# Latent attention: key tiles copied by VectorE into three rotating buffers, and values computed as tokens by features

## What was changed

The 8 value tiles leave the pipeline, which now has 20 steps. Values are computed directly as tokens by features: the latent's 128 tokens are the stationary side, and two weight tiles of 256 x 512 (four heads each) the moving side, so that 12 value rows of 128 tokens x 512 features come out, each of six matmuls of 512 columns, with no transposes. Rows 0 and 1 are computed beside the last key's sum, rows 2 to 5 after it, and rows 6 to 11 between the first and the second pair of score blocks. ScalarE copies the even rows and VectorE the odd rows from PSUM to the arena.

For keys, VectorE copies tile n from PSUM into one of three buffers in turn (`T[:, 2]`, `T[:, 3]`, `SQSUM`) and multiplies tile n-2 by its root after that copy, where before it multiplied tile n-1. ScalarE squares VectorE's copy instead of PSUM, and copies keys no more. Query tiles are left as they are. The parts left out below rename tile numbers, choose PSUM banks by them, and declare semaphores.

```diff
...
     t += [(3, P, lambda g, c=h * 192: columns(g["mla_w_uq"][0], c)) for h in range(8)]
-    t += [(2, P, lambda g, c=h * 256 + o: columns(g["mla_w_ukv"][0], c)) for o in (0, 128) for h in range(8)]
+    t += [(2, P, lambda g, c=h * 256: columns(g["mla_w_ukv"][0], c)) for h in range(8)]
+    t += [(8, P, lambda g, u=u: value_columns(g["mla_w_ukv"][0], u)) for u in range(2)]
     t += [(8, P, lambda g, c=m * P: columns(g["mla_w_out"][0], c)) for m in range(8)]
...
     return t
+def value_columns(w, u):
+    return np.concatenate([columns(w, h * 256 + 128) for h in range(4 * u, 4 * u + 4)], axis=1)
...
                dst=MK0 + h * NT) for h in range(8)]
-    s += [dict(kind="turn", latent="kv", k=2, dmas=1, segs=ALL, dst=MV0 + h * P, pitch=D) for h in range(8)]
     return s
...
+        FIRST_KEY, LAST_KEY = 12, 19
+        def key_buffer(n):
+            return (T[:, 2, :], T[:, 3, :], SQSUM[:, :])[n % 3]
+        def value_bank(i):
+            return PS[:, (2, 3, 0, 1)[i % 4], :]
+        def value_ready(i):
+            return (sems["lin_done"], V_T + 1 + i // 6) if i % 6 == 5 else (sems["v_done"], i + int(i < 5))
+        def value_rows(i):
+            return f_(MV0 + i % 6 * D + i // 6 * NX, NX)
         def down_latent(m):
             return f_(LC0 + (m * NX if m < 3 else 3 * NX + (m - 3) * NT), NX if m < 3 else NT)
         def down_shift(m):
             return ST[:, 48 + 2 * m:50 + 2 * m]
         MLA_ROPES, ROPES, ROPE_LAG = 5, 13, 4
-        MLA_TAILS = 28
+        MLA_TAILS = 20
         KPE_TURNED = f_(8448, NX)
...
-            def pipeline(specs, lin):
+            def pipeline(specs, lin, beside):
                 tail = Tail()
                 for n in range(len(specs) + 1):
                     if n < len(specs):
                         lin(n, specs[n])
+                    else:
+                        beside()
                     if n >= 1:
...
                     pe.wait_ge(sems["rs_made"], ROOTS_AHEAD + 2)
-            pipeline(specs, lin)
-            pe.wait_ge(*C.at("tail_sum", on="tail_made"))
-            pe.wait_ge(sems["rope_made"], MLA_ROPES)
-            pe.wait_ge(*C.at("free_a"))
+            def value_row(i):
+                t = C.n["lin_done"]
+                if i % 6 == 0:
+                    pe.wait_ge(sems["w_lo"], t + 1)
+                if i < 4:
+                    pe.wait_ge(*C.at("free_a", lag=int(i < 2)))
+                else:
+                    pe.wait_ge(sems["v_odd" if i % 2 else "v_even"], i // 2 - 1)
+                a = CN0 + i % 6 * P
+                for k in range(2):
+                    w = slice(k * NX, (k + 1) * NX)
+                    rows_hi, rows_lo = r_(a + k * NT, P), r_(a + 1536 + k * NT, P)
+                    mm(value_bank(i), rows_hi, w_hi(t)[:, w], start=(k == 0), stop=False)
+                    mm(value_bank(i), rows_lo, w_hi(t)[:, w], start=False, stop=False)
+                    last = mm(value_bank(i), rows_hi, w_lo(t)[:, w], start=False, stop=(k == 1))
+                last.then_inc(*C.out("lin_done" if i % 6 == 5 else "v_done"))
+            def first_values():
+                value_row(0)
+                value_row(1)
+            pipeline(specs, lin, first_values)
             VM = AF[:, MV0:MV0 + 6 * D].rearrange("p (t v) -> p t v", v=D)
...
+            for i in range(2, 6):
+                value_row(i)
+            pe.wait_ge(*C.at("tail_sum", on="tail_made"))
+            pe.wait_ge(sems["rope_made"], MLA_ROPES)
             plain(0)
             plain(1)
             rotated(0)
+            for i in range(6, 12):
+                value_row(i)
             for p in range(18):
                 for s in (2 * p, 2 * p + 1):
+                    if s == 2:
+                        pe.wait_ge(*C.next("v_even", 6))
+                        pe.wait_ge(*C.next("v_odd", 6))
                     if 2 <= s < 34:
...
                         t = ahead()
-                        act.wait_ge(*C.at("lin_done"))
-                        wait(act, C.at("tail_sum", on="tail_made"))
-                        src, nt = lin_at(t, sp_["segs"], slots), width(sp_["segs"])
-                        if sp_["kind"] == "norm":
-                            step(T[:, par, 0:nt], src, ACT.Square, "act_own")
-                            step(T[:, 2 + par, 0:nt], src, ACT.Copy, "free_a")
+                        if n >= FIRST_KEY:
+                            act.wait_ge(*C.next("key_taken"))
+                            step(T[:, par, :], key_buffer(n), ACT.Square, "free_a")
                         else:
-                            step(T[:, par, 0:nt], src, ACT.Copy, "free_a")
+                            act.wait_ge(*C.at("lin_done"))
+                            wait(act, C.at("tail_sum", on="tail_made"))
+                            src = lin_at(t, ONLY_X, slots)
+                            step(T[:, par, 0:NX], src, ACT.Square, "act_own")
+                            step(T[:, 2 + par, 0:NX], src, ACT.Copy, "free_a")
                     if n >= 1:
...
                     latent_high(1)
+                if n == 20:
+                    ahead()
+                    value_row(0)
+            def value_row(i):
+                act.wait_ge(*value_ready(i))
+                step(value_rows(i), value_bank(i), ACT.Copy, "v_even")
             for m in range(6):
...
+            value_row(2)
+            value_row(4)
+            ahead()
+            exps(0)
+            value_row(6)
+            exps(1)
+            value_row(8)
+            value_row(10)
             for p in range(18):
                 for s in (2 * p, 2 * p + 1):
-                    if s < 32:
+                    if 2 <= s < 32:
                         exps(s)
...
             def pipeline(specs, latents):
+                def tail(n):
+                    s_ = specs[n]
+                    nt = width(s_["segs"])
+                    C.n["tail_sum"] += 1
+                    dve.wait_ge(*C.next("tail_rs"))
+                    step(stt, "tail_made", f_(s_["dst"], nt), key_buffer(n) if n >= FIRST_KEY else T[:, 2 + n % 2, 0:nt], v_(s_["gain"]),
+                         T[:, 4 + n % 2, 0:nt], ALU.mult, ALU.mult)
                 for n in range(len(specs) + 1):
                     latents(n)
+                    if FIRST_KEY <= n <= LAST_KEY:
+                        t = C.n["lin_done"]
+                        dve.wait_ge(sems["lin_done"], t + 1)
+                        dve.wait_ge(sems["tail_made"], n - 1 if n < FIRST_KEY + 2 else n - 2)
+                        step(cp, "key_taken", key_buffer(n), lin_at(t, ALL, 2), after=C.at("rope_made") if n == FIRST_KEY + 2 else None)
                     if n < len(specs):
                         ahead()
-                    if 1 <= n <= len(specs):
-                        par, s_ = (n - 1) % 2, specs[n - 1]
-                        C.n["tail_sum"] += 1
-                        nt = width(s_["segs"])
-                        if s_["kind"] == "norm":
-                            dve.wait_ge(*C.next("tail_rs"))
-                            step(stt, "tail_made", f_(s_["dst"], nt), T[:, 2 + par, 0:nt], v_(s_["gain"]), T[:, 4 + par, 0:nt],
-                                 ALU.mult, ALU.mult)
-                        else:
-                            dve.wait_ge(*C.at("tail_sum"))
-                            rows = AF[:, s_["dst"]:s_["dst"] + nt // P * s_["pitch"]].rearrange("p (t v) -> p t v", v=s_["pitch"])[:, :, 0:P]
-                            step(cp, "tail_made", rows, flat(2 + par)[:, 0:nt].rearrange("p (t v) -> p t v", v=P))
+                    if 1 <= n <= FIRST_KEY:
+                        tail(n - 1)
+                    if n >= FIRST_KEY + 2:
+                        tail(n - 2)
+                    if n == len(specs):
+                        tail(n - 1)
                     if n >= ROPE_LAG and specs[n - ROPE_LAG].get("rope") is not None:
...
                     rotate(KPE0, True)
+                if n == 20:
+                    ahead()
+                    value_row(1)
+            def value_row(i):
+                dve.wait_ge(*value_ready(i))
+                step(cp, "v_odd", value_rows(i), value_bank(i))
             for m in range(6):
...
             C.n["sc_done"] = 3 * GH
-            for p in range(18):
+            value_row(3)
+            value_row(5)
+            ahead()
+            negated_max(0)
+            negated_max(1)
+            value_row(7)
+            probs(0)
+            value_row(9)
+            probs(1)
+            value_row(11)
+            for p in range(1, 18):
                 ended = 2 * (p // 4 - 1) if p > 4 and p % 4 == 1 else None
...
```

More of the change, by code:

```diff
@@ L39 @@
 ADA_FIRST, ADA_STEPS, FIRST = 16, 96, 8
-FFN_T = (33, 135)
-PACKED = ((0, 25), (93, 136), (195, 229), (289, 323))
+FFN_T = (33, 129)
+PACKED = ((0, 25), (93, 130), (189, 223), (283, 317))
+V_T = FFN_T[1] - 10
 LN_EXP_SET = 6
@@ L382, in lin_at @@
             if slots == 4:
-                return PS[:, upper + t % 4, :]
```

(5 more changed lines are left out.)

## The program it belongs to

```python
def mla_qkv(h, w_down, q_lora_norm, kv_lora_norm, w_uq, w_ukv, q_norm, k_norm, rope, want_q):
    c_q, c_kv, k_pe = jnp.split(h @ w_down, [MLA_Q_RANK, MLA_Q_RANK + MLA_KV_RANK], axis=-1)
    kv = (rmsnorm(c_kv, kv_lora_norm) @ w_ukv).reshape(B, L, MLA_HEADS, MLA_NOPE + MLA_V)
    k_nope, v = kv[..., :MLA_NOPE], kv[..., MLA_NOPE:]
    k_nope = rmsnorm(k_nope, k_norm[:MLA_NOPE])      # per head, over its 128 features
    ...
def block_softmax_attention(q, k, v):                # q: 512 tokens, k and v: 768 tokens
    s = jnp.einsum('bqhd,bkhd->bhqk', qblk, k) * scale
    p = jax.nn.softmax(s, axis=-1)
    return jnp.einsum('bhqk,bkhv->bqhv', p, v)
```

## Baseline

| | before |
|---|---|
| time, median of 3 runs | 2897.76 us (2897.2 to 2900.31) |
| the profiled execution: time, span | 2897.56 us, 2895.8 us |
| TensorE matmul busy | 2838.5 us (98%) |
| VectorE, ScalarE busy | 1749.3 us (60%), 1211.9 us (42%) |
| granted TensorE clock, mean | 0.998 |
| chain that ended last | PE 86%, DVE 6%, issue 4%, ACT 3% |
| stage 1062 to 1097 us (keys) | PE 30.81, ACT 27.56, DVE 12.04 us busy of 35.00 |
| stage 1097 to 1117 us (values, first scores) | PE 18.27, ACT 9.01, DVE 10.99 us busy of 20.00 |
| stage 1117 to 1247 us (attention) | PE 124.61, DVE 60.03, ACT 52.59 us busy of 130.00 |

### Profiler output for the unedited kernel

How to read it: one execution, slowest core, us unless ns; L and a number is a source line. 1 busy time by engine, 2 the same in 40 slices (tenths; PEclk the granted TensorE clock), 3 DMA queues, 4 the chain that set the end, 5 groups by cost and what they waited for, 6 DMA issues and landing times.

```text
span 2895.8 us, 37302 instructions
## 1 busy us (share of the span) xinstructions
PE 2838.5 (98%) x14430; PEld 2390.9 (83%) x14430; DVE 1749.3 (60%) x2649; ACT 1211.9 (42%) x1846; POOL 59.0 (2%) x115
## 2 busy tenths in 40 slices
PE   8999999999999999999999999999999999999999
PEld 6998799999999966788888876578888765688887
DVE  5755758754674454447546468865355488765463
ACT  4225745321333384445324355553233455643231
POOL 0000000000000000000000010000000000000000
PEclk9999999999999999999999999999999999999999
DMA  7530023333432110012322231122233221123223
GB/s 287 194 124 30 1 91 119 123 134 105 129 122 71 58 61 28 1 64 94 101 96 95 95 113 66 30 80 95 95 100 106 97 84 48 49 94 107 87 97 107
DMA packets 74352, 266.20 MB, mean 92 GB/s; under 512 B 8912, under 2 KB 12496, under 8 KB 72896
## 3 DMA queue, kind: packets, MB, share of 16 engines
q1 hardware_dynamic: 64224, 230.31, 23.8%
q0 software_dynamic: 9952, 33.50, 3.4%
HBM read 253.55 MB, written 2.10 MB: 88 GB/s over the span
## 4 chain that ended last, share of the span: by engine, by line
PE 86%; DVE 6%; issue 4%; ACT 3%; DMA 0%; SPq 0%; ACTq 0%; DVEq 0%
PE psum L725 75%; DVE arena L1847 2%; ACT temps L1321 2%; DVE row_stats L1847 2%; PE psum L1058 2%; PE psum L1266 1%; PE psum L1204 1%; PE psum L1066 1%; PE psum L1086 1%; ACT arena L1321 1%; DVE temps L1847 1%; DMA w_raw<-in_weights 0%; PE psum L1186 0%; PE psum L1136 0%; PE psum L1253 0%
## 5 line engine op out<-in xcount | busy, mean ns | idle before, releaser
L725 PE MATMUL psum<-arena_r,w_hi 128*128 128x512 f32 (+3 forms) x7736 | 2075.8, 368 | 2.6 <-DVE arena_r L1847 1.8
L725 PEld LDWEIGHTS psum<-arena_r,w_hi 128*128 128x128 f32 x7736 | 1392.7, 188 | 221.6 <-issue 61.5
L725 PE MATMUL psum<-arena_r,w_lo 128*128 128x512 f32 (+4 forms) x3868 | 1260.0, 363 | 0.0
L725 PEld LDWEIGHTS psum<-arena_r,w_lo 128*128 128x128 f32 x3868 | 711.2, 188 | 82.8
L1847 DVE TENSOR_TENSOR w_lo<-w_raw,w_hi 128x1024 fp32r<-128x1024 f32 (+4 forms) x383 | 456.0, 1191 | 497.2 <-ACT w_hi L1321 496.2
L1321 ACT ACTIVATE w_hi<-w_raw 128x1024 fp32r<-128x1024 f32 (+4 forms) x383 | 393.8, 1029 | 518.2 <-DMA w_raw<-in_weights 518.0
L1321 ACT ACTIVATE temps<-temps 128x512 f32<-128x512 f32 (+2 forms) x202 | 132.2, 657 | 150.8 <-DVE temps L1847 148.6
L1847 DVE SCALAR_TENSOR_TENSOR temps<-psum,vectors,temps 128x511 f32<-128x511 f32 x246 | 150.9, 655 | 62.1 <-ACT temps L1321 60.2
L1321 ACT ACTIVATE arena<-psum 128x768 f32<-128x768 f32 (+1 forms) x126 | 90.9, 727 | 166.3 <-PE psum L725 59.3
L1321 ACT ACTIVATE arena_r<-temps 128x512 fp32r<-128x512 f32 (+1 forms) x103 | 70.7, 686 | 143.2 <-DVE temps L1847 143.2
L1847 DVE TENSOR_TENSOR arena_r<-temps,arena_r 128x512 fp32r<-128x512 f32 (+1 forms) x103 | 78.1, 758 | 78.6 <-ACT arena_r L1321 78.6
(11 more groups left out here) (204 smaller groups left out, 2107.8 us busy)
## 6 DMA issues: line engine op xcount, KB each, us to landing
w_raw<-in_weights SPq DMA_DIRECT2D x259, 512.0 KB, 3.3
w_raw<-in_weights SPq DMA_DIRECT2D x64, 704.0 KB, 4.0
arena<-in_ada SPq DMA_DIRECT2D x32, 512.0 KB, 3.6
arena<-in_ada POOLq DMA_DIRECT2D x24, 512.0 KB, 4.6
modulation_weights<-in_ada POOLq DMA_DIRECT2D x24, 512.0 KB, 3.8
arena<-in_ada_first SPq DMA_DIRECT2D x8, 1024.0 KB, 19.3
w_raw<-in_weights SPq DMA_DIRECT2D x32, 256.0 KB, 2.7
modulation_weights<-arena POOLq DMA_DIRECT2D x60, 128.0 KB, 1.9
```

The lines of the kernel that those rows point to most:

```text
L725: last = mm(lin_at(t, segs, slots, upper)[:, s:s + m], w[:, c], x(k, s, m), start=(k == 0 and a == 0), stop=(k == n_k - 1 and a == 2))
```

## Expected

The prediction took a loop between ScalarE and VectorE to bound the key steps, with no engine full. Keys 5 to 7 us, transposes 5.3, drains 3 and score gap 4 sum to 17 to 19 us saved: 2880 us, 2874 to 2887.

## Measured

Change in run time: -0.67%.

The changed kernel takes 2879.57 us (median; 2879.38 to 2879.83) against 2899.03 us (2897.2 to 2900.49) before, a ratio of 0.9933 with a 95% interval of 0.9916 to 0.995. The profiled executions have spans of 2878.0 and 2895.8 us, both at a granted clock of 0.998.

What follows compares the result with a forecast made beforehand.

Steps and rivals of the forecast that it cites:

- A key step was bound by a loop between ScalarE and VectorE: Key steps: ScalarE and VectorE wait on each other, about 4.3 us a step; after the change TensorE bounds at 3.4 to 3.6.
- Eight keys would save 5 to 7 us: Key steps of the pipeline: shorter steps for eight keys save 5 to 7 us in all.
- 12 us of the values: Value part: transposes 5.3 us, drain and similar wait 3 us, six rows between score pairs 4 us.
- the first one or two: Start of the key steps: the first one or two of the eight keys win nothing.
- the copy off ScalarE, and the product a step later: Key steps: these two edits leave VectorE about 2 us beside its weight split, ScalarE about 3 us, and TensorE the bound.
- The transposes, 5.3 us: Value tiles: eight times 0.66 us of transposes goes, 5.3 us, while the linear work stays.
- the drains, 3 us: Last value's copy to first scores, 2.8 us, filled by rows 2 to 5; with the keys-to-values wait, 3 us.
- the score gap: Between first and second pair of scores: some 8.3 us, of which TensorE needs about 4.1; six rows use the other 4.
- Six value rows between the first two pairs of scores, 4 us: Between first and second pair of scores: six value rows put there use 4 us of some 8.3 us.
- The strongest way to a slower kernel: Keys: VectorE's in-order copy makes one serial chain, about 6.2 us a key, 15 us lost against 12 won, 2901 us; slower 0.03.

## Looking back

### Why the time came out as forecast, and which step was mis-sized

The forecast was 2880 us, in a range of 2874 to 2887, and the measured median is 2879.57 us. The stage from the down projection to the end of attention became 17.2 us shorter. The main cause is that TensorE waits less there, 1.0 us and not 8.7 between the first key and the second pair of scores; with these waits went eight times 0.66 us of transposes and 2.0 us that score matmuls lost at a lower granted clock. The reworked values with the old key steps win 12.9 us of the 17.2, and the reworked keys, on top of that, 4.3 us. Since the medians differ by 19.5 us and the stage by 17.2, the closeness of the number owes something to what varies ahead of the stage.

- **A key step was bound by a loop between ScalarE and VectorE, and would become TensorE's at 3.4 to 3.6 us.** Right: the step fell from 4.31 to 3.37 us, which is 2.08 us of linear tile and 1.29 us of sum with no gap, a little under the estimate.
- **Eight keys would save 5 to 7 us, added to 12 us of the values.** This term was sized too high beside the values. With the key steps alone put back the kernel's stage took 4.3 us longer. Alone, without the new values, the keys win 6.0 us, and the values without the new keys 12.9 us, each near its forecast; the addition failed, as 1.8 us of waiting where keys turn into values falls away by either part, and I had put that wait under the values. By the starts of the sums, corrected for the 0.7 us by which the changed run was ahead, the first three keys won 0.1 us together, the next four about 0.9 us each and the last 0.2. At the entry ScalarE's first two squares now wait for VectorE's copy behind the query products; I had let "the first one or two" win nothing, but 5 to 7 us at 0.7 to 0.9 us a step is seven to eight shares.
- **What does it: the copy off ScalarE, and the product a step later.** I named both and did not weigh them. With the product one step back and the copy left on VectorE the stage became 5.8 us longer and the step took 4.46 us, worse than before. With the copy back on ScalarE and the product kept late it became 0.6 us longer. So the late product, which a third buffer allows, carries 3.7 of the keys' 4.3 us, and the moved copy adds 0.6; the copy moved alone made the stage 1.5 us longer than the old key steps (5.8 against 4.3).
- **The transposes, 5.3 us, and the drains, 3 us.** No run took these apart. Together they are what is left when the keys' 4.3 us and the 4.0 us of the score gap are taken from 17.2: 8.9 us. Two kernels bear this out: with the new keys and the score gap in both, the one with value tiles and transposes has a stage of 255.1 us and the one with value rows 247.9 us, 7.2 us less, and the 1.8 us where keys turn into values are gone in both. With 5.3 us for eight times 0.66 us, 3.6 us remain for the drains, near the 3 us forecast; that split is worked out and not measured. Of the 2.8 us that I read as the drain in front of the first scores, TensorE idled only 1.3 us (0.24 and 1.05).
- **Six value rows between the first two pairs of scores, 4 us.** Right in size: with the rows moved ahead of the first scores the stage took 4.0 us longer. The account was incomplete: I saw 8.3 us of which TensorE "needs 4.1" and took the rest for waiting. Only 2.2 us were; the other 2.0 us were the eight matmuls behind the wait, 4.54 instead of 2.58 us at a granted clock of 0.73 and then 0.55.
- **The strongest way to a slower kernel, copy, square, sum, root and product in one chain of 6.2 us.** It did not come, as the copy of the next tile stands ahead of the product of an older one on VectorE. Its nearest relative, the product put back one step, took 4.46 us a step.

### What to carry to other kernels

When two engines hand tiles to each other in turn and neither is full, look first for the operation that closes the loop and let it lag one more tile behind, with one more buffer; here that was worth 3.7 us, while moving work off ScalarE lost 1.5 us with the loop closed and won 0.6 us once it was open. Put independent matmuls where TensorE waits for a first result, and price such a gap by how long the work behind it takes as well, since the clock may fall. Parts of a change that end the same wait do not add up: run each alone before summing them.

### What the runs showed of the hardware that was not expected

The gap of 2.27 us without matmuls ahead of the second pair of scores was followed by a lower granted clock in all three kernels that have it: 0.73 and then 0.55 in the kernel before, 0.51 and then 0.69 in the changed kernel with value rows 6 to 11 moved ahead of the first scores, 0.50 and then 0.72 in the kernel before with its keys alone changed. Their eight score matmuls took 4.46 to 4.54 us, and 2.58 us at 1.00. Read by half microseconds, the kernel before shows 0.50 without a break from 1121.8 to 1124.8 us, the lower of the clock's two levels, 1.2 and 2.4 GHz; the longer windows cover some of both. A gap of 1.47 us ahead of the third pair had no such sequel: from 1127 to 1245 us the granted clock read 1.00.

A gap of this length does not settle it alone. Much earlier the kernel before has three gaps like it, each ahead of twelve transposes of 128 x 128 (start, us, instruction, idle before):

```profile
278.23 2.61 PE L842 MATMUL psum<-fixed_constants,arena 128*128 128x128 f32 x12 [2.19 <-DVE arena L1847]
...
303.00 1.65 PE L842 MATMUL psum<-fixed_constants,arena 128*128 128x128 f32 x12 [2.28 <-DVE arena L1847]
...
327.02 1.65 PE L842 MATMUL psum<-fixed_constants,arena 128*128 128x128 f32 x12 [2.28 <-DVE arena L1847]
```

Behind the first the granted clock fell to 0.50, behind the other two it stayed at 1.00. In two other profiles, of the changed kernel with its key steps as before and with the copy on ScalarE, it fell behind the second as well, and the twelve took 2.79 us, though no edit touches that place. That is a part of what varies ahead of the stage; what decides it stays open.

That the array's clock is gated to half by how busy TensorE has been is stated in the Trainium skill, "TensorE: Matmul & The Clock Gate", section "Part 1: The HAM clock gate"; the 0.50 seen here agrees with it.
